# States of both scan directions side by side in four buffers and kept once, tokens transposed in whole banks, carried parts multiplied a step later

## The chip, the cores and the metric

One Trainium2 chip; the same program runs on 8 NeuronCores, each on its own data (two context sequences of 256 tokens and one latent sequence of 1024, 1536 tokens or 12 chunks of 128 per core). The metric is the device time of the slowest core, in microseconds (us).

## The reference

Two layers. The stage that the change touches is the bidirectional Mamba-2 scan of layer 0, chunk by chunk, for 4 groups of 4 heads with 64 channels and a state of 128:

```python
acs = jnp.cumsum(dt * a_neg, axis=2)
lmat = jnp.exp(jnp.where(tril[:, :, None, None], seg, -jnp.inf))
cb = jnp.einsum("bcign,bcjgn->bcijg", cm, bm)
y_diag = jnp.einsum("bcijg,bcijgr,bcjgrp->bcigrp", cb, lmat, xdt)
decay_end = jnp.exp(acs[:, :, -1:] - acs)
chunk_states = jnp.einsum("bcjgn,bcjgr,bcjgrp->bcgrpn", bm, decay_end, xdt)
chunk_decay = jnp.exp(acs[:, :, -1])
def step(h, inp):
    dec, st = inp
    return h * dec[..., None, None] + st, h
h_final, h_in = lax.scan(step, h0, (...chunk_decay..., ...chunk_states...))
y_off = jnp.einsum("bcign,bcigr,bcgrpn->bcigrp", cm, jnp.exp(acs), h_in)
...
y = yf + rev(yb) + a_d * xs;  y = y * silu(z);  y = y * rsqrt(mean(y^2 over the group) + eps) * a_norm_w
```

Around it: a projection of every token, a causal-like convolution of width 4 with SiLU, a Conformer branch, an output projection with LayerNorm, and a second layer (gMLP). None of that is changed.

## The kernel before

Every engine has its own instruction queue, written out by hand; semaphores tie the queues together (`of(...)` is the semaphore and value at which something is done, `up(...)` counts it). The stages follow one another: start and adaLN, the Conformer branch, the scan, the output projection with LayerNorm and the V tiles of layer 1, the gMLP, the last projection.

The scan stage is one loop over steps n = -13 to 50 in each of the five queues. Steps 0 to 47 are the 4 groups times 12 chunks (`g, i = n // 12, n % 12`); while group g is scanned, group a = g + 1 is prepared in the same steps (`a, st = n // 12 + 1, n % 12`). So twelve steps are a period. Preparing a group is: projections (`raw`, steps 11, 0 to 2, 4 to 6), convolution as 4 diagonal matmuls (`conv4`, steps 3 and 7), transposes to token order (`tokens`, steps 4, 5 and 8), the gate's projection (`gate_z`, steps 8 to 10), and the chunk states (`state`, steps 9 to 11 and 0 to 3 of the next period, by `states_at`).

PSUM has 8 banks. Banks 0 and 1 are a ring for projections, convolution, transposes, gate, carried exponents (E) and sums of squares; 2 and 3 hold exponents, 4 and 5 a block's within-chunk sums, 6 a carried product, 7 both the chunk products `cb` (once per block of 4 steps) and every state product S. `bank(b, what)` makes TensorE wait until the last content of bank b has been read.

A state step k handles one chunk of each direction. GpSimd weights x (`end_weights`, L1431), TensorE multiplies (S, L514), ScalarE copies the running state to bf16 for the scan (`h_in`, L822), VectorE decays the state in place (L1153, after that copy) and adds S from bank 7 (L1164), or copies it at a sequence's first chunk (L1161). S of step k+1 needs bank 7 free, so it waits for the add of step k.

One scan step n: TensorE makes exponents (`ex`, L531, with `cb`, L525, at a block's first step), ScalarE takes their exponential (L806), VectorE multiplies (L1184, with masks L1177 at a block's first step), TensorE sums at the next step (`chunk_y`, L563 and L557). TensorE also makes E (L540) and the carried product (`off`, L546, bank 6); ScalarE takes the exponential of E (L813), VectorE multiplies the two (`chunk_carried`, L1203), GpSimd adds the two directions (L1445). A block ends with a block sum (VectorE, L1210), the gate (GpSimd, L1452), squares (ScalarE, L831), their sum (TensorE, L571), a reciprocal root (ScalarE, L839 and L841) and the output (VectorE, L1218). SyncE writes that to ltD, reads the exponent rows (16 small transfers a block) and writes final states.

Before, within a step VectorE does the carried product of step n itself, behind the masks, weighted chunk products and token copies of n, and its state steps come last. ScalarE switches tables between SiLU and Exp in steps 3, 7, 8, 9 and 10 (1.28 us a load). `h_in` is held twice, for alternate groups.

## Time and profile before

| what | value |
|---|---|
| three runs, median | 1376.35 us (1375.05 and 1468.91 the others) |
| profiled execution, own time | 1382.68 us |
| its slowest core's span | 1380.8 us (cores 1367.9 to 1380.8) |
| around the span | 1.9 us |
| granted TensorE clock, mean of that core | 0.877 |
| scan stage, steps 0 to 47 | 426.7 us to about 872 us of the span |
| scan's last block and first transfers of the next stage | to about 905 us |

The profiled execution is the one that the terms below are taken from; the median is that of the unprofiled runs. A timeline row gives start, duration and instruction, and in brackets how long the engine had been idle and what released it. A row of groups gives how many instructions, their busy time, the mean of one in ns, and the idle time before them by releaser.

### The profile page before, as it was taken

Reading aid. Unit: us, or ns where it says so; the run is one execution under the profiler, and the core shown is the slowest. Engines: PE = TensorE matmul, PEld = TensorE weight load, DVE = VectorE, ACT = ScalarE, POOL = GpSimd, SP = SyncE. Lnnn points to the kernel's source line nnn. Section 1 sums busy time; section 2 is a strip of 40 time slices with the busy share of each in tenths; the row PEclk is TensorE's granted clock in tenths of the full one; section 3 lists DMA queues with packets and bytes.
Section 4 is the critical chain, followed back from the end, with each engine's and each line's share of the span. In section 5 each row is a group of like instructions: output and inputs, shape, how many; then the busy total and the mean of one; then the engine's idle time right before and its main releaser. Section 6 shows DMA issues by size and latency. Waiting matters only on the chain.

```text
span 1380.8 us, 18801 instructions; the slowest of 8 cores (1367.9 to 1380.8 us)
## 1 busy us (share of the span) xinstructions
PE 1016.4 (74%) x5715; PEld 490.9 (36%) x5715; DVE 705.9 (51%) x1071; ACT 468.8 (34%) x798; POOL 503.2 (36%) x450
## 2 busy tenths in 40 slices
PE   0476888965367666667667746478888899999995
PEld 0233445542123332223223312133444444444442
DVE  4134366431555445733653396254555655555675
ACT  2112223221464455436554644213333411111222
POOL 1006754742574136413731454233223200000376
PEclk9888899988688788779978955599999999999998
DMA  9936666687551101201010134483221973441143
GB/s 178 224 91 127 128 126 138 143 162 186 122 136 40 35 12 22 53 12 25 26 39 17 33 75 119 95 223 124 92 92 10 249 123 47 51 54 19 49 150 122
DMA packets 102958, 130.17 MB, mean 94 GB/s; under 512 B 42088, under 2 KB 85608, under 8 KB 98768
## 3 DMA queue, kind: packets, MB, share of 16 engines
q0 software_dynamic: 36032, 48.21, 23.1%
q1 hardware_dynamic: 66832, 80.78, 18.7%
q8 instruction: 50, 0.82, 0.2%
q14 instruction: 44, 0.36, 0.1%
HBM read 141.79 MB, written 35.38 MB: 128 GB/s over the span
## 4 chain that ended last, share of the span: by engine, by line
PE 51%; issue 12%; DVE 11%; DMA 9%; ACT 8%; POOL 6%; SPq 2%; DVEq 0%; POOLq 0%; ACTq 0%
PE ps L682 12%; PE ps L629 12%; PE ps L470 5%; PE ps L379 5%; DMA arena<-wbr 4%; PE ps L649 3%; POOL arena L1352 3%; PE ps L503 2%; DMA arena<-ada 2%; DMA arena<-ltD 2%; PE ps L531 1%; PE ps L403 1%; PE ps L484 1%; ACT arena L806 1%; ACT arena L813 1%
## 5 line engine op out<-in xcount | busy, mean ns | idle before, releaser
L629 PE MATMUL ps<-arena 128*128 128x512 bf16 x768 | 173.3, 385 | 19.4 <-DMA arena<-ltD 18.4
L682 PE MATMUL ps<-arena 128*128 128x512 bf16 x768 | 173.5, 378 | 3.5 <-DVE arena L1310 3.5
L379 PE MATMUL ps<-arena 128*128 128x512 bf16 x576 | 136.9, 395 | 24.5 <-DMA arena<-wbr 16.4
L1510 POOL TENSOR_TENSOR arena<-arena 128x1024 f32<-128x1024 f32 x24 | 56.8, 2367 | 194.9 <-ACT arena L903 194.9
L629 PEld LDWEIGHTS ps<-arena 128*128 128x128 bf16 x768 | 75.9, 99 | 115.4 <-issue 26.4
L470 PE MATMUL ps<-arena 128*128 128x512 bf16 x384 | 114.0, 461 | 4.0 <-DVE arena L1110 2.8
L1061 DVE SCALAR_TENSOR_TENSOR arena<-arena,ps 128x256 bf16<-128x256 f32 (+1 forms) x32 | 57.3, 1883 | 109.8 <-ACT arena L732 103.4
L1184 DVE SCALAR_TENSOR_TENSOR arena<-arena 128x512 bf16<-128x512 f32 x96 | 69.0, 759 | 85.7 <-ACT arena L806 83.4
L682 PEld LDWEIGHTS ps<-arena 128*128 128x128 bf16 x768 | 72.5, 97 | 83.5 <-issue 3.6
L649 PE MATMUL ps<-arena 128*128 128x512 bf16 x384 | 88.5, 383 | 17.0 <-ACT arena L918 17.0
L1445 POOL TENSOR_TENSOR arena<-arena 128x512 f32<-128x512 f32 x24 | 31.1, 1296 | 177.8 <-DVE arena L1203 165.6
L379 PEld LDWEIGHTS ps<-arena 128*128 128x128 bf16 x576 | 57.0, 101 | 99.0 <-issue 40.1
L1203 DVE TENSOR_TENSOR arena<-ps,arena 128x512 f32<-128x512 f32 x48 | 33.0, 688 | 104.5 <-ACT arena L813 62.1
L1352 POOL TENSOR_TENSOR arena<-arena 128x640 bf16<-128x640 f32 x64 | 84.4, 1369 | 0.0
L939 ACT ACTIVATE arena<-ps 128x512 f32<-128x512 f32 x48 | 28.8, 600 | 143.4 <-PE ps L682 143.4
L1318 DVE TENSOR_TENSOR arena<-ps,arena 128x512 f32<-128x512 f32 x48 | 33.3, 694 | 69.7 <-PE ps L682 63.3
L470 PEld LDWEIGHTS ps<-arena 128*128 128x128 bf16 x384 | 42.5, 115 | 71.3 <-issue 46.3
L1153 DVE TENSOR_TENSOR arena<-arena 128x256 f32<-128x256 f32 x72 | 64.4, 935 | 4.5 <-ACT arena L822 4.5
L1250 DVE TENSOR_TENSOR arena<-ps,arena 128x512 f32<-128x512 f32 x48 | 33.3, 693 | 65.0 <-PE ps L629 39.6
L1345 POOL DMA_DIRECT2D arena<-wug x16 | 14.1, 882 | 141.6 <-PE ps L673 121.3
L1431 POOL TENSOR_TENSOR arena<-arena 128x256 bf16<-128x256 bf16 x88 | 60.6, 714 | 13.0 <-PE ps L514 13.0
L514 PE MATMUL ps<-arena 128*128 128x256 bf16 x88 | 20.0, 316 | 61.1 <-DVE arena L1164 44.2
(190 smaller groups left out, 1790.4 us busy)
## 6 DMA issues: line engine op xcount, KB each, us to landing
arena<-ada POOLq DMA_DIRECT2D x12, 1024.0 KB, 10.9
arena<-xin SPq DMA_DIRECT2D x16, 512.0 KB, 14.0
arena<-wout POOLq DMA_DIRECT2D x8, 1024.0 KB, 12.5
arena<-wug POOLq DMA_DIRECT2D x16, 512.0 KB, 5.7
cD<-arena SPq DMA_DIRECT2D x8, 784.0 KB, 5.7
arena<-cD SPq DMA_DIRECT2D x8, 784.0 KB, 5.4
arena<-wbr POOLq DMA_DIRECT2D x8, 768.0 KB, 14.5
arena<-ltD SPq DMA_DIRECT2D x12, 512.0 KB, 4.3
```

Of the source, the lines that this page charges most:

```text
L379: m = e.matmul(b, w[:, k, j * 128:(j + 1) * 128], hT[:, k, tb * 512:(tb + 1) * 512], start=(k == 0), stop=(k == 7))
L470: m = e.matmul(b, S1[:, k, jt * 128:(jt + 1) * 128], hT[:, k, tb * 512:(tb + 1) * 512], start=(k == 0), stop=(k == 7))
L629: m = e.matmul(b, V[:, c, kt, :] if L_ else ltt[c % 3][:, kt, :], w[:, k, :], start=(kt == 0), stop=(kt == 15))
L649: m = e.matmul(b, hT[:, k, c * 128:(c + 1) * 128], wv[vb][:, k, :], start=(k == 0), stop=(k == 7))
L682: m = e.matmul(b, w[:, k, (1 - j) * 128:(2 - j) * 128], hT[:, k, tb * 512:(tb + 1) * 512], start=(k == 0), stop=(k == 7))
L1061: a = e.scalar_tensor_tensor(u[:, :, o:o + w // 8].rearrange("p q j -> p j q"), bA2[i % 2][:, so:so + w].rearrange("p (j q) -> p j q", q=8 ...
L1153: e.tensor_tensor(v464(hs[d][s]), v464(hs[d][s]), Etab[:, c, 1, hsl].unsqueeze(2).broadcast_to([128, 4, 64]), ALU.mult).then_inc(*up("dve_ ...
L1184: e.scalar_tensor_tensor(MT[d][i % 2], L[di].rearrange("p (r i) -> p r i", r=4), 1.0, CBm[d][:, q * 128:(q + 1) * 128].unsqueeze(1).broadc ...
L1250: e.tensor_tensor(otmp[nh], ps[bank_of[("out", L_, c, nh)]], gate_b[:, r, sl], ALU.mult).then_inc(*up("dve_out", "read", ("out", L_, c, nh)))
L1352: e.tensor_tensor(T2[ct % 2][:, g, :].rearrange("p (w c) -> p w c", c=16), wtab[:, ct * 8 + g, :].unsqueeze(2).broadcast_to([128, 40, 16]) ...
L1431: t = e.tensor_tensor(v464(xdd[k % 2][:, i, :]), v464(sets[g % 2]["x_tok"][:, o[k][1], :]), bc_p(wdd[:, o[k][1], hsl]), ALU.mult)
L1510: e.tensor_tensor(xt[c % 3], xh[c % 3], lnp["lng"], ALU.mult).then_inc(*up("pool_ln", "lnout_g", L_, c))
```

## The change

It does the following; the numbers of steps are those of a period.

- The running states of both directions lie side by side in one tile of 512 columns, in four such buffers in turn (`hs`); hs[3] takes the given start state. State step k reads buffer k-1 and writes buffer k: one decay of 512 columns and one add of 512 instead of two of 256 each. The decay waits for the ScalarE copy of two steps earlier (its target's last reader), not for that of one step earlier. The decay factors are gathered once into `Tdec` by 22 small copies in the branch stage.
- `h_in` is held once, ordered by k; ScalarE copies 512 columns at a time, at other steps (`copies_at`), and waits for the former group's carried products (step 3's and step 11's).
- States: two a step, at steps 9, 10, 11, 0, 1 and one at 2 (before: 1, 1, 2, 2, 2, 2, 1). The first of a step stands right behind the step's exponents on every engine, the second at its end.
- Token transposes fill a whole bank (8, then 4 tiles, two copies) instead of three times 4.
- VectorE multiplies the carried part of step n at the start of step n+1; block sum, gate, squares, sum of squares, reciprocal root and output move to steps 1, 1, 2, 3, 3, 4 behind their block's last step (before: 1, 1, 1, 2, 2, 3), the last two kinds of TensorE's and ScalarE's at or near a step's start. The reciprocal root has a buffer of its own.
- Final states are written at steps 10 and 11 instead of 0; block outputs to ltD at every fourth step together with the exponent rows. The loop has one step more.

```diff
+        chunk_at = lambda d, k: (order2 if d == "f" else order1)[k][1]
+        step_of = lambda d, c: [o[1] for o in (order2 if d == "f" else order1)].index(c)
+        state_at = lambda k: hs[{0: 0, 1: 1, 2: 0, 3: 2}.get(k, k % 2)]
+
         def states_at(n):
 
             a, st = n // 12 + 1, n % 12
-            if a < 4 and 9 <= st:
-                return [(a, k) for k in ((0,), (1,), (2, 3))[st - 9] if a >= 0]
-            if 1 <= a and st < 4 and a <= 4:
-                return [(a - 1, k) for k in (4 + 2 * st, 5 + 2 * st)]
+            if 0 <= a < 4 and 9 <= st:
+                return [(a, k) for k in (2 * (st - 9), 2 * (st - 9) + 1)]
+            if 1 <= a <= 4 and st < 3:
+                return [(a - 1, k) for k in (6 + 2 * st, 7 + 2 * st) if k < NT - 1]
             return []
+
+        def copies_at(n):
+
+            a, st = n // 12 + 1, n % 12
+            if 0 <= a < 4 and 9 <= st < 11:
+                return [(a, 2 * (st - 9) + 1)]
+            if 1 <= a <= 4 and st < 3:
+                return [(a - 1, k) for k in ((4, 5, 6, 7), (8, 9), (10, 11))[st]]
...
@@ -487,13 +503,13 @@
             def tokens(g, jt):
                 G = sets[g % 2]
                 src = G["xaT"][jt] if jt < 2 else G["BT"]
-                for cq in range(3):
-                    e.wait_ge(*of("conva", g, jt, cq))
-                    ring((0, 1), "tok", g, jt, cq)
-                    for j in range(4):
-                        c = cq * 4 + j
-                        m = e.transpose(psb[bank_of[("tok", g, jt, cq)]][:, j * 128:(j + 1) * 128], src[:, c * 128:(c + 1) * 128], cb16["ident"])
-                    m.then_inc(*up("pe_fill", "tok", g, jt, cq))
+                for half, cs in enumerate((range(8), range(8, NT))):
+                    ring((0, 1), "tok", g, jt, half)
+                    for c in cs:
+                        if c % 4 == 0:
+                            e.wait_ge(*of("conva", g, jt, c // 4))
+                        m = e.transpose(psb[bank_of[("tok", g, jt, half)]][:, c % 8 * 128:(c % 8 + 1) * 128], src[:, c * 128:(c + 1) * 128], cb16["ident"])
+                    m.then_inc(*up("pe_fill", "tok", g, jt, half))
 
             def gate_z(g, tb):
...
 
-            for n in range(-13, 51):
+            for n in range(-13, 52):
                 a, st = n // 12 + 1, n % 12
+                if n >= 7 and n % 4 == 3:
+                    block_squares((n - 7) // 12, (n - 7) % 12 // 4)
                 if 0 <= n < 48:
                     chunk_front(n)
+                for g, k in states_at(n)[0:1]:
+                    state(g, k)
                 if 0 <= a < 4:
                     if st == 0:
                         raw(a, 0, 1)
@@ -605,11 +624,9 @@
                     chunk_carried(n)
                 if 1 <= n <= 48:
                     chunk_y(n - 1)
-                if n >= 5 and n % 4 == 1:
-                    block_squares((n - 5) // 12, (n - 5) % 12 // 4)
                 if 0 <= a < 4 and st == 8:
                     tokens(a, 2)
...
-                        e.wait_ge(*(of("h0", g, d) if first else of("h", g, d, k - 1)))
-                        e.activation(h_in[g % 2][d][:, c, :], hs[d][s], AF.Copy).then_inc(*up("act_scan", "h_in_" + d, g, k))
-                        C.at[("h_in", g, k)] = C.at[("h_in_" + d, g, k)]
+            def hand_on(g, k):
+                if g and k == 1:
+                    e.wait_ge(*of("off", g - 1, 3))
+                elif g and k == 4:
+                    e.wait_ge(*of("off", g - 1, 11))
+                e.wait_ge(*(of("h0", g) if k == 4 else of("h", g, k - 1)))
+                e.activation(h_in[:, :, k, :], hs[3] if k == 4 else state_at(k - 1), AF.Copy).then_inc(*up("act_scan", "h_in", g, k))
 
...
                     chunk_carried(n)
-                for g, k in states_at(n):
-                    state(g, k)
-                if n >= 4 and n % 4 == 0:
-                    block_squares((n - 4) // 12, (n - 4) % 12 // 4)
-                if n >= 5 and n % 4 == 1:
-                    block_rstd((n - 5) // 12, (n - 5) % 12 // 4)
+                for g, k in copies_at(n):
+                    hand_on(g, k)
+                if n >= 6 and n % 4 == 2:
+                    block_squares((n - 6) // 12, (n - 6) % 12 // 4)
                 if 0 <= a < 4 and st in (8, 9, 10):
...
+                for i, d in enumerate("fb"):
+                    for k in range(NT - 1):
+                        t = e.tensor_copy(Tdec[:, k, :, 4 * i:4 * i + 4], Etab[:, chunk_at(d, k), 1, 16 * i:16 * i + 16].rearrange("p (g r) -> p g r", g=4))
+                t.then_inc(*up("dve_tables", "Tdec"))
 
...
+                    e.wait_ge(*of("tok", g, jt, half))
+                    pv = psb[bank_of[("tok", g, jt, half)]][:, 0:(cs.stop - cs.start) * 128].rearrange("p (j d) -> p j d", d=128)
+                    dst = G["x_tok"][:, cs, jt * 128:(jt + 1) * 128] if jt < 2 else G["B_tok"][:, cs, :]
+                    e.tensor_copy(dst, pv).then_inc(*up("dve_fill", "read", ("tok", g, jt, half)))
 
             def state(g, k):
-                if k == NT - 1:
-                    return
-                for i, (d, o) in enumerate((("f", order2), ("b", order1))):
-                    s, c, first, last = o[k]
-                    if not (first and s < 2):
-                        hsl = slice(16 * i + 4 * g, 16 * i + 4 * g + 4)
-                        e.wait_ge(*of("h_in_" + d, g, k))
-                        e.tensor_tensor(v464(hs[d][s]), v464(hs[d][s]), Etab[:, c, 1, hsl].unsqueeze(2).broadcast_to([128, 4, 64]), ALU.mult).then_inc(*up("dve_state", "dec", g, d, k))
-                e.wait_ge(*of("S", g, k))
-                for i, (d, o) in enumerate((("f", order2), ("b", order1))):
-                    s, c, first, last = o[k]
-                    pS = ps[7][:, i * 256:(i + 1) * 256]
-                    if first and s < 2:
-                        if g:
-                            e.wait_ge(*of("stored", g - 1, d, s))
-                        a = e.tensor_copy(hs[d][s], pS)
-                    else:
-                        e.wait_ge(*of("dec", g, d, k))
-                        a = e.tensor_tensor(hs[d][s], hs[d][s], pS, ALU.add)
-                    a.then_inc(*up("dve_state", "h", g, d, k))
-                C.at[("read", ("S", g, k))] = C.at[("h", g, "b", k)]
+
+                H = state_at(k)
+                if g and k in (1, 3):
+                    for d in "fb":
+                        e.wait_ge(*of("stored", g - 1, d, k // 2))
+                if k in (0, 2):
+                    if k == 2 or g:
+                        e.wait_ge(*(of("dec", g, 1) if k == 2 else of("h_in", g - 1, 11)))
+                    if k == 2:
+                        e.wait_ge(*of("h_in", g, 1))
+                    e.wait_ge(*of("S", g, k))
+                    e.tensor_copy(H.rearrange("p d x -> p (d x)"), ps[7]).then_inc(*up("dve_state", "h", g, k))
+                else:
+                    e.wait_ge(*of("h", g, k - 1))
+                    if k == 4:
+                        e.wait_ge(*of("h0", g))
+                    if k in (4, 6, 7, 8, 9, 10):
+                        e.wait_ge(*of("h_in", g, 3 if k == 4 else k - 1))
+                    for d in "fb" if k == 5 else ():
+                        e.wait_ge(*of("stored", g, d, 0))
+                    e.tensor_tensor(H.rearrange("p d (r q) -> p (d r) q", r=4), (hs[3] if k == 4 else state_at(k - 1)).rearrange("p d (r q) -> p (d r) q", r=4),
+                                    Tdec[:, k, g, :].unsqueeze(2).broadcast_to([128, 8, 64]), ALU.mult).then_inc(*up("dve_state", "dec", g, k))
+                    e.wait_ge(*of("S", g, k))
+                    e.wait_ge(*of("dec", g, k))
+                    e.tensor_tensor(H.rearrange("p d x -> p (d x)"), H.rearrange("p d x -> p (d x)"), ps[7], ALU.add).then_inc(*up("dve_state", "h", g, k))
+                C.at[("read", ("S", g, k))] = C.at[("h", g, k)]
 
             def chunk_front(n):
...
@@ -1217,26 +1241,29 @@
                         e.wait_ge(*of("ya", (B - 1) // 3, (B - 1) % 3, p))
                     e.scalar_tensor_tensor(yo[p], tp[B % 2][p], P("anormT", g * 2 + p, g * 2 + p + 1), rst, ALU.mult, ALU.mult).then_inc(*up("dve_scan", "yo", g, blk, p))
 
-            for n in range(-13, 51):
+            for n in range(-13, 52):
                 a, st = n // 12 + 1, n % 12
+                if 1 <= n <= 48:
+                    chunk_carried(n - 1)
+                if n >= 5 and n % 4 == 1:
+                    block_y((n - 5) // 12, (n - 5) % 12 // 4)
+                if n >= 8 and n % 4 == 0:
+                    block_out((n - 8) // 12, (n - 8) % 12 // 4)
                 if 0 <= n < 48:
                     chunk_front(n)
+                for g, k in states_at(n)[0:1]:
+                    state(g, k)
                 if a == 0 and 1 <= st < 9:
                     branch_scale(st - 1)
                 if 0 <= a < 4 and st in (4, 5):
                     tokens(a, st - 4)
                 if a == 0 and 3 <= st < 11:
                     branch_gate(st - 3)
-                if 0 <= n < 48:
-                    chunk_carried(n)
-                if n >= 4 and n % 4 == 0:
-                    block_y((n - 4) // 12, (n - 4) % 12 // 4)
                 if 0 <= a < 4 and st == 8:
                     tokens(a, 2)
-                for g, k in states_at(n):
+                for g, k in states_at(n)[1:2]:
                     state(g, k)
-                if n >= 6 and n % 4 == 2:
-                    block_out((n - 6) // 12, (n - 6) % 12 // 4)
+            block_out(3, 2)
 
 
```

Where the instructions stand now, at three places of the second period (steps n = 12 to 23, group 1 scanned while group 2 is prepared).

**TensorE, steps 0 and 1** (n = 12, 13). Before: L514 state products, L470 projection tiles, L525 chunk products, L531 exponents, L540 carried exponents, L546 carried products, L563 and L557 within-chunk sums. After, the same in that order: L529, L486, L540, L546, L555, L561, L578 and L572.

```order
L514 MATMUL ps<-arena 128x256 x4
L470 MATMUL ps<-arena 128x512 x8
L525 MATMUL ps<-arena 128x128 x4
L531 MATMUL ps<-arena 128x512 x2
L470 MATMUL ps<-arena 128x512 x16
L540 MATMUL ps<-arena 128x128 x4
L546 MATMUL ps<-arena 128x128 x4
L563 MATMUL ps<-arena 64x128 x8
L514 MATMUL ps<-arena 128x256 x4
L531 MATMUL ps<-arena 128x512 x2
```

```order
L529 MATMUL ps<-arena 128x256 x2
L486 MATMUL ps<-arena 128x512 x8
L540 MATMUL ps<-arena 128x128 x4
L546 MATMUL ps<-arena 128x512 x2
L529 MATMUL ps<-arena 128x256 x2
L486 MATMUL ps<-arena 128x512 x16
L555 MATMUL ps<-arena 128x128 x4
L561 MATMUL ps<-arena 128x128 x4
L578 MATMUL ps<-arena 64x128 x8
L529 MATMUL ps<-arena 128x256 x2
L546 MATMUL ps<-arena 128x512 x2
L529 MATMUL ps<-arena 128x256 x2
```

Two states in a row at a step's end became one right behind the exponents and one at the end, with the projection tiles between them.

**VectorE, steps 4 and 5** (n = 16, 17). Before: L1177 masks, L1184 weighted chunk products, L1143 token copies, L1203 carried product, L1210 block sum. After: L1227 carried product, L1242 block's output, L1203 masks, L1210 weighted chunk products, L1164 token copies, L1234 block sum.

```order
L1177 TENSOR_TENSOR arena<-ps,arena 128x512 x2
L1184 SCALAR_TENSOR_TENSOR arena<-arena 128x512 x2
L1143 COPY arena<-ps 128x4x128 x3
L1203 TENSOR_TENSOR arena<-ps,arena 128x512
L1210 TENSOR_TENSOR arena<-ps,arena 128x512 x2
L1184 SCALAR_TENSOR_TENSOR arena<-arena 128x512 x2
L1143 COPY arena<-ps 128x4x128 x3
```

```order
L1227 TENSOR_TENSOR arena<-ps,arena 128x512
L1242 SCALAR_TENSOR_TENSOR arena<-arena 128x512 x2
L1203 TENSOR_TENSOR arena<-ps,arena 128x512 x2
L1210 SCALAR_TENSOR_TENSOR arena<-arena 128x512 x2
L1164 COPY arena<-ps 128x8x128
L1164 COPY arena<-ps 128x4x128
L1227 TENSOR_TENSOR arena<-ps,arena 128x512
L1234 TENSOR_TENSOR arena<-ps,arena 128x512 x2
L1210 SCALAR_TENSOR_TENSOR arena<-arena 128x512 x2
L1164 COPY arena<-ps 128x8x128
L1164 COPY arena<-ps 128x4x128
```

The carried product and the output of the block before now stand ahead of the masks and the token copies.

**ScalarE, steps 2 and 3** (n = 14, 15). Before: L806 exponentials, L779 projection tile, L813 carried exponential, L822 hand-on copies, L790 conv SiLU. After: L823, L796, L830, L838 and L807 in that order, with L846 a block's squares and L854, L856 its reciprocal root.

```order
L806 ACTIVATE arena<-ps 128x512 x2
L779 ACTIVATE arena<-ps 128x512
L813 ACTIVATE arena<-ps 128x512
L822 ACTIVATE arena<-arena 128x256 x4
L806 ACTIVATE arena<-ps 128x512 x2
L790 ACTIVATE arena<-ps,arena 128x512 x6
L813 ACTIVATE arena<-ps 128x512
```

```order
L823 ACTIVATE arena<-ps 128x512 x2
L796 ACTIVATE arena<-ps 128x512
L830 ACTIVATE arena<-ps 128x512
L838 ACTIVATE arena<-arena 128x2x256 x2
L846 ACTIVATE arena<-arena 128x512 x2
L823 ACTIVATE arena<-ps 128x512 x2
L854 ACTIVATE arena<-ps,arena 128x512
L856 ACTIVATE arena<-arena 128x512
L807 ACTIVATE arena<-ps,arena 128x512 x6
L830 ACTIVATE arena<-ps 128x512
```

A block's squares end step 2, and its reciprocal root stands ahead of step 3's six SiLU.


## Rows read from the trace of the kernel before

**Rows 1.** Start:end, length, busy PE, PEld, DVE, ACT, POOL (count), clock, DMA share, GB/s

```profile
426.70:551.40 124.70, 84.75 (x498) 38.25 (x498) 59.60 (x99) 63.11 (x106) 47.76 (x57) 0.83 0.11 21
551.40:677.80 126.40, 84.35 (x507) 38.19 (x506) 64.11 (x103) 64.09 (x109) 49.92 (x54) 0.82 0.13 27
677.80:802.60 124.80, 82.08 (x500) 37.12 (x498) 63.21 (x103) 64.05 (x108) 43.20 (x49) 0.84 0.15 32
802.60:883.00 80.40, 44.03 (x261) 18.58 (x260) 55.63 (x86) 34.03 (x68) 39.45 (x42) 0.50 0.36 87
```

**Rows 2.** Who waited for whom, 551 to 803 us: total us, times, longest

```profile
PE ps L495 <- DVE arena L1143: 25.3, 6, 6.6
...
PE ps L514 <- DVE arena L1164: 22.7, 6, 5.5
...
PE ps L525 <- DVE arena L1164: 11.9, 3, 4.8
...
PE ps L514 <- DVE arena L1161: 7.5, 2, 3.8
```

**Rows 3.** TensorE's timeline in the second period

```profile
562.15 0.58 PE L514 MATMUL ps<-arena 128*128 128x256 bf16 x2 [5.48 <-DVE arena L1164]
...
563.63 5.61 PE L470 MATMUL ps<-arena 128*128 128x512 bf16 x16
...
574.15 0.72 PE L531 MATMUL ps<-arena 63*128 63x512 bf16 x2
...
608.31 0.60 PE L531 MATMUL ps<-arena 63*128 63x512 bf16 x2
...
651.68 0.60 PE L531 MATMUL ps<-arena 63*128 63x512 bf16 x2
...
665.03 3.62 PE L503 MATMUL ps<-arena 128*128 128x512 bf16 x16
```

**Rows 4.** Groups by line, 426.7 to 883 us: VectorE, ScalarE, GpSimd

```profile
L1184 DVE SCALAR_TENSOR_TENSOR arena<-arena 128x512 bf16<-128x512 f32 x96 | 69.0, 759 | 85.7 <-ACT arena L806 83.4 <-DVE arena L1177 1.5 <-PE ps L540 0.5
L1203 DVE TENSOR_TENSOR arena<-ps,arena 128x512 f32<-128x512 f32 x48 | 33.0, 688 | 104.5 <-ACT arena L813 62.1 <-PE ps L563 31.3 <-PE ps L531 11.0
L1218 DVE SCALAR_TENSOR_TENSOR arena<-arena 128x512 bf16<-128x512 f32 x24 | 18.5, 810 | 5.3 <-ACT arena L841 5.3
L1143 DVE COPY arena<-ps 128x512 bf16<-128x512 bf16 x27 | 10.6, 419 | 4.6 <-PE ps L495 4.6
...
L806 ACT ACTIVATE arena<-ps 128x512 f32<-128x512 f32 x96 | 52.2, 594 | 15.9 <-PE ps L531 13.7 <-DVE arena L1184 2.0
L790 ACT ACTIVATE arena<-ps,arena 128x512 bf16<-128x512 f32 x36 | 24.2, 690 | 8.9 <-PE ps L484 7.6 <-PE ps L481 1.3
L831 ACT ACTIVATE arena<-arena 128x512 bf16<-128x512 f32 x24 | 14.8, 628 | 46.8 <-POOL arena L1452 46.8
L806 ACT ACT_TABLE_LOAD x10 | 12.8, 1283 | 0.5 <-PE ps L531 0.3
L839 ACT ACTIVATE arena<-ps,arena 128x512 f32<-128x512 f32 x12 | 8.2, 686 | 22.0 <-POOL arena L1445 15.2 <-PE ps L563 5.4 <-PE ps L571 1.4
...
L1438 POOL TENSOR_TENSOR arena<-arena 128x512 bf16<-128x512 bf16 x46 | 49.6, 1080 | 17.9 <-PE ps L563 17.8
```

**Rows 5.** One line's instructions: the decays (duration min/median/max in ns)

```profile
L1153 DVE TENSOR_TENSOR arena<-arena x72: 408/806/2989, 418.9 to 832.0; 128x256 f32<-128x256 f32 x72
```

**Rows 6.** Timeline of VectorE in the branch stage, after the tables

```profile
242.18 0.17 DVE L993 TENSOR_TENSOR arena<-ps,arena 128x8 f32<-128x8 f32 x1 [1.34 <-PE ps L347]
...
246.54 2.42 DVE L1061 SCALAR_TENSOR_TENSOR arena<-arena,ps 128x256 bf16<-128x256 f32 x2 [2.17 <-ACT arena L732]
```

**Rows 7.** TensorE's timeline at the end of the scan

```profile
870.10 0.64 PE L563 MATMUL ps<-arena 128*64 128x128 bf16 x8
...
877.28 1.01 PE L571 MATMUL ps<-arena 128*128 128x512 bf16 x2 [4.85 <-ACT arena L831]
```

125 lines of the change are left out of this document (59 added, 66 removed).

## The prediction

> **What bounds the kernel now.** I read the stretches first: they show TensorE as the engine that the others are arranged around, and the scan stage as the place where it is idle. A period of twelve steps takes 124.7, 126.4 and 124.8 us; TensorE is busy 84 of these, ScalarE and VectorE about 64, GpSimd under 50, and the granted clock is 0.82 to 0.84 of full speed, so both levels, 2.4 and 1.2 GHz, occur [rows 1]. No engine is full: the period is a sum of hand-overs. Next, who waited for whom: in two periods TensorE waited 25.3 us for VectorE's token copies, and 22.7, 11.9 and 7.5 us for its state adds and copies, 67.4 together or 33.7 a period [rows 2]. Of 42 idle us that is the part that the change addresses. Last, the timeline, for what a wait costs afterwards: behind a 5.48 us wait 16 projection matmuls took 5.61 us, while 16 of the same size elsewhere took 3.62 [rows 3]. The clock had dropped after the idle time, so a long wait costs about 2 us more where projections follow it.
>
> The marks of the second period: 551.4, step 2's exponents at 574.15, step 5's at 608.31, step 9's at 651.68, the end at 677.8 [rows 1, 3]. So steps 0-1 take 22.8 us, 2-4 34.2, 5-8 43.4, 9-11 26.1.
>
> **Prices.** VectorE: two weighted products 1.4 us (0.69 to 0.76 each), carried product 0.69, masks 1.3 (same size as the carried product, twice), a block's output 1.6, token copy 0.42 for 512 columns, so an estimated 0.7 for 1024. ScalarE: two exponentials 1.2, a carried exponential 0.6, square 0.63, root 0.69 + 0.63, SiLU 0.69, table load 1.28. GpSimd: x weighting 1.1 [rows 4]. TensorE at full clock: 1.8 a projection tile (half of 3.62), and I estimate 0.55 for the exponents (0.60 with its tail), 0.9 for E, carried product and sum. **The decay of 512 columns** isn't in the trace. Below, it is no dearer than two of 256 at their shortest, 0.8; above, two at their median, 1.6; a two-input product of 512 columns takes 0.69 at best, and the mean decay of 256 is 0.95, 0.54 over its shortest [rows 4, 5]. I take 1.2 (0.69 + 0.54), since one instruction meets GpSimd once where two met it twice. An add of 512 is 0.69.
>
> **Steps 0 and 1.** The first state product is issued behind the exponents but waits until VectorE has read `cb` out of bank 7, and VectorE does carried product, block output and masks first: 0.7 + 1.6 + 1.3, started 0.5 before the step. Its wait is 2.0 us. Then two projection tiles, E, carried product and sum, to 7.8 us. The second state product needs the add of state 6, whose decay waits for ScalarE's copy of state 4, and that stands behind this step's own carried exponential: from E's end, 0.7 + 0.6 + 0.6 for exponential and two copies, decay 1.2, add 0.7: it comes at 11.8, a wait of 3.7. Step 1 pays 1.3 us for decay and add 7 and about 2 us of low clock, then nothing at its end: 9.2. Together 21.0 against 22.8. So the chain that the interleaving was to hide is hidden in step 1 and not in step 0.
>
> **Steps 2 to 4.** Step 2: the state product waits 2.0 for decay and add 9 (their copy follows E of step 1), then one tile: 6.2 against 9. Step 3 opens with the block's sum of squares, and the squares stand last in ScalarE's step 2, behind the copy of state 10, which needs decay, add and weighted products: TensorE waits 2.9. Then ScalarE has exponentials, root, table load, six SiLU, table load, carried exponential: 1.2 + 1.3 + 1.3 + 4.1 + 1.3 + 0.6 = 9.8, and TensorE's convolution moves at its pace: 12.8 for the step. Step 4: no `cb` wait any more (before, state 10 stood in front of it); but VectorE does carried product (from 1.8, when the exponential is ready), output, masks, weighted products and then the first token copy, which ends at 7.3. The projection that wants its bank waits 5.3, and runs partly at the low clock: 13.0. Together 32.0 against 34.2. The token wait of step 4 grows, since two instructions moved ahead of it, and the state wait ahead of it goes.
>
> **Steps 5 to 8.** Step 5: before, ScalarE's exponentials stood behind squares that waited for GpSimd's gate; the squares are now a step later and don't wait. VectorE: carried product, block sum 1.3, weighted products, copy: 4.7, so the wait is 3.6 and the step 10.7. Step 6 has no wait: 5.6. Step 7 opens with the sum of squares (1.4) and gets the root (1.3) in front of its table load: 11.2, before 9. Step 8: the token copy stands behind carried product, output, masks and products: wait 3.5, and the carried product waits 1.4 for its bank: 12.2, before 13.9. Together 39.7 against 43.4.
>
> **Steps 9 to 11.** The second state product of each waits for the first one's read, which stands behind the step's weighted products: 2.6, 3.1 and 3.6 us, covered by nothing on TensorE, since the gate's projection comes after it. With 1 to 2 us of low clock in all 27.5 against 26.1.
>
> A regular period is then 120.2, so -6.2 and -4.6 for the second and third, 126.4 and 124.8 before [rows 1]. The first period has no former block: no sum of squares and root in step 3 (-4.2), no output in steps 0 and 4 (-1.3, -1.4): 113.3 against 124.7, -11.4.
>
> **Group 3**, without preparation, runs at the low clock throughout, 0.50 [rows 1]. From 802.6 to the end of step 46's sums at 870.7 it takes 68.1 [rows 7]. By the same counting: steps 0 to 3 take 8.9, 6.4, 3.5 and 7.6 (before 31, so -4.7), and the eight others about 4.3 each, VectorE's 3.1 a step plus the squares' waits (-3.3). Together -8. SyncE's 16 transfers of exponent rows per four steps set a floor under that, which these 17 us of four steps stay above. The last block's chain (4.85 us until its squares [rows 7]) keeps its links: 0.
>
> **Small terms.** `Tdec`: 22 copies at about 0.17, the price of a tiny product, are 3.7 us on VectorE in a place where it next idles 2.17 [rows 6]: bounds 0 and +3.7, I take +1.5, since that idle time covers the rest. Token and state steps of group 0's preparation hide behind the branch's larger VectorE work: 0. Final states and outputs at new steps on SyncE, the added GpSimd waits for ltD: 0 to +1.5, since nobody on the path waits for them; I take 1.5. Queued behind the added GpSimd wait at the end is the first LayerNorm product, which comes over 15 us later.
>
> **Sum**: -11.4 - 6.2 - 4.6 - 8 + 1.5 + 1.5 = -27.2. The profiled execution's 1382.68 becomes 1355.5. The median of the runs is 0.46% below that execution, which gives 1349.3: I say 1350 us. About 2% is what a measurement of this kernel can tell from no change, and this is 1.9%.
>
> **A rule against the change.** The decays' 408 ns at best and 2989 at worst show something that holds them [rows 5]. The Trainium skill, page SBUF — State Buffer, section Who interferes with whom, says that VectorE and GpSimd share a port pair under an exclusive lock, and that a VectorE product with both inputs in SBUF blocks, or is blocked by, a GpSimd operation that reads SBUF for the whole instruction. By that rule the trace agrees: GpSimd's weightings (1.08 us) run in just these steps. The rule would let each of the five decays on the path (4, 5, 6, 7, 9) wait for a whole weighting, 1.8 instead of 1.2, 3 us a group and 12 in all: the sum would be -15.
>
> **Rivals.** *The waits really go* (0.18): half of the 33.7 us a period, because my waits of 3.7, 2.9, 5.3 and 3.6 assume queues that all run at TensorE's heels, while VectorE and ScalarE have a third of the period free [rows 1, 2]. Three periods -51, group 3 -8: 1324, or 1318 on the median's scale; 1305 if the clock rises too. Against it: each of these waits has a named instruction in front. *No gain in the periods* (0.22): the waits that I count come to 44 us a period, as much as before, and I charge the low clock 8 us where it took 10 to 14; if it takes as much, only group 3 and part of the first period gain: -12 to -8, 1366 to 1370. *Slower* (0.10): ScalarE paces TensorE. Squares and root, 2.6 us a block [rows 4], stand directly ahead of steps 3, 7 and 11; if each block then costs 2.6, a table load's 1.3 and 2 of low clock beyond my count, that is 17.7 a period, three periods +53 less 27: 1409, 1403 as a median. It decides from about 9 us a period. *The transforms do not act as said*: that states are still one chain through ScalarE's copy is true in steps 0 and 1 and is in the sum.
>
> **Chances.** Forecast 0.50 (1336 to 1363, half of it on either side of 2%), waits go 0.18, no gain 0.22, slower 0.10. Faster by over 2%: 0.25 + 0.18 = 0.43; slower by over 2%: 0.07 of the slower case; within: 0.50. The range runs from 1316, the near end of the first rival, to 1376, which takes in no gain and the bounds of the small terms.
>
> **What would show it.** Right: periods of about 113, 120 and 120 us and group 3 about 60; waits of TensorE for the decay chain of about 3.7 at step 0's end and none at step 1's; a token wait near 5 in step 4 and near 3.6 in step 5; convolution steps 3 and 7 longer, with waits before the sums of squares. Wrong: periods under 110, with the granted clock above 0.87; or token waits of 6 and more; or convolution waits for ScalarE over 5 us; decays at a mean over 1.5 us.

## The result, and the profile after

The changed kernel takes 1409.83 us as a median of four runs (1404.4 to 1411.94), against 1379.3 for four of the kernel before: ratio 1.020, 95% interval 1.016 to 1.023. It is slower, by 1.6 to 2.3%; the forecast was 1350, with 1316 to 1376 as its range. The profiled execution took 1411.94 us. In some executions of most of these kernels some cores are granted a lower clock and the time is longer (up to 1482.92 us for the kernel before); ratios leave the longest of these out, medians take all in.

All rows of this part are of core 3, the core of the rows ahead of the prediction (1380.8 us before, 1401.7 after). Its exponents start at 430.7, 558.0, 691.1 and 822.2 us, before at 426.7, 551.4, 677.8 and 802.6. The windows between, which answer to [rows 1]:

```profile
core 3: us, PE busy (x) PEld busy (x) DVE busy (x) ACT busy (x) POOL busy (x), PEclk, DMA share, GB/s
430.70:558.00 127.30, 86.94 (x499) 39.01 (x498) 57.80 (x76) 61.67 (x96) 52.16 (x54) 0.81 0.12 23
558.00:691.10 133.10, 89.53 (x508) 39.44 (x507) 62.89 (x81) 62.58 (x99) 54.22 (x54) 0.79 0.13 26
691.10:822.20 131.10, 86.36 (x500) 38.18 (x498) 60.99 (x80) 62.50 (x98) 47.04 (x47) 0.80 0.14 29
822.20:902.60 80.40, 42.65 (x257) 18.64 (x256) 63.57 (x70) 33.76 (x60) 42.00 (x35) 0.50 0.34 80
```

The periods grew by 2.6, 6.7 and 6.3 us, the granted clock fell from 0.82 to 0.79 in the second, and TensorE's busy time rose from 84.35 to 89.53 for the same work: time at 1.2 GHz. TensorE's idle time is 43.6 us in the second period (133.1 less 89.53) and was 42.05, so of the 6.7 us more 5.2 are busy time. Group 3 is unchanged. In medians over the eight cores the stretches compare like this (us; the last column is from step 47's exponents to the end):

| | start to step 0 | period 1 | 2 | 3 | group 3 | rest |
|---|---|---|---|---|---|---|
| before | 421.3 | 123.8 | 126.4 | 124.8 | 64.8 | 515.7 |
| after | 429.7 | 127.1 | 133.1 | 131.1 | 64.5 | 516.7 |

Lengths of the second period's steps, from one step's first exponents to the next's, 0 to 11:

```
before  11.3 11.5  9.0 15.6  9.5 14.7  5.8  9.0 13.9  9.3  7.6  9.2
after    9.9  9.5  9.5 10.5 14.2 13.5  7.2 10.3 15.1 11.1 11.7 10.7
```

Steps 0, 1 and 3 became shorter, as meant (8.5 us), steps 4 to 11 together longer (14.8), though step 5 alone is 1.2 shorter. TensorE's waits in the second and third period, which answer to [rows 2] (engine and line, who was waited for: sum, times, longest):

```profile
PE ps L486 <- DVE arena L1164: 22.0, 4, 6.0
PE ps L529 <- DVE arena L1191: 16.9, 6, 4.7
PE ps L529 <- DVE arena L1178: 14.2, 4, 3.6
PE ps L519 <- DVE arena L1164: 9.9, 2, 4.9
PE ps L586 <- ACT arena L846: 9.1, 4, 2.9
PE ps L529 <- POOL arena L1455: 4.4, 2, 2.2
...
PE ps L529 <- DVE arena L1203: 2.2, 2, 1.1
PE ps L540 <- DVE arena L1191: 1.1, 1, 1.1
```

Token copies (L1164) cost 31.9 us, before 25.3; state adds and copies (L1191, L1178) 31.1, before 42.1; the sums of squares wait 9.1 for ScalarE's squares. So the waits for state adds and copies gave 11.0 us in two periods; token copies and squares took 15.7. Nor are the 11.0 all gain: the state products wait 4.4 us for GpSimd's weighting (before 2.1) and 2.2 for the masks that read `cb`, which those of the kernel before did not, and all waits of the state products and `cb` together fell only from 44.2 to 38.8. What a wait drags along is in TensorE's timeline, which answers to [rows 3]:

```profile
605.35 5.40 PE L486 MATMUL ps<-arena 128*128 128x512 bf16 x16 [6.05 <-DVE arena L1164]
...
617.83 5.98 PE L486 MATMUL ps<-arena 128*128 128x512 bf16 x16 [4.97 <-DVE arena L1164]
...
651.32 6.30 PE L519 MATMUL ps<-arena 128*128 128x512 bf16 x16 [4.93 <-DVE arena L1164]
...
663.22 0.38 PE L529 MATMUL ps<-arena 128*128 128x256 bf16 x2 [3.51 <-DVE arena L1178]
663.44 5.30 PE L519 MATMUL ps<-arena 128*128 128x512 bf16 x16
...
673.98 0.58 PE L529 MATMUL ps<-arena 128*128 128x256 bf16 x2 [3.58 <-DVE arena L1178]
674.36 5.06 PE L519 MATMUL ps<-arena 128*128 128x512 bf16 x16
...
686.84 0.58 PE L529 MATMUL ps<-arena 128*128 128x256 bf16 x2 [4.72 <-DVE arena L1191]
687.22 3.62 PE L486 MATMUL ps<-arena 128*128 128x512 bf16 x8
```

Sixteen projection matmuls take 3.62 us at 2.4 GHz. Behind these waits they take 5.06 to 6.30, in part at 1.2 GHz, and the last row has 8 in 3.62, all of it at 1.2 GHz. Why the copies were late, on VectorE and GpSimd in step 4 and the step after:

```profile
598.84 0.69 DVE L1227 TENSOR_TENSOR arena<-ps,arena 128x512 f32<-128x512 f32 x1 [9.20 <-ACT arena L830]
599.44 2.41 DVE L1242 SCALAR_TENSOR_TENSOR arena<-arena 128x512 bf16<-128x512 f32 x2
601.78 1.28 DVE L1203 TENSOR_TENSOR arena<-ps,arena 128x512 f32<-128x512 f32 x2
603.30 1.30 DVE L1210 SCALAR_TENSOR_TENSOR arena<-arena 128x512 bf16<-128x512 f32 x2 [0.25 <-DVE arena L1203]
604.51 1.02 DVE L1164 COPY arena<-ps 128x1024 bf16<-128x1024 bf16 x2
...
613.91 3.17 DVE L1210 SCALAR_TENSOR_TENSOR arena<-arena 128x512 bf16<-128x512 f32 x2
617.00 1.01 DVE L1164 COPY arena<-ps 128x1024 bf16<-128x1024 bf16 x2
```

```profile
599.67 1.63 POOL L1469 TENSOR_TENSOR arena<-arena 128x512 f32<-128x512 f32 x1 [1.43 <-DVE arena L1227]
...
613.60 2.93 POOL L1476 TENSOR_TENSOR arena<-arena 128x512 f32<-128x512 f32 x2 [0.86 <-DVE arena L1234]
```

The copy waited from 599 on behind carried product, output, masks and weighted products. The output took 2.41 us while GpSimd summed, the weighted products 3.17 beside its gate and 1.30 alone. The rows of GpSimd name what started it: the carried product (L1227) and the block sum (L1234), which the change put just ahead of these VectorE instructions. The groups by line, answering to [rows 4], show it as a whole: weighted products 1068 ns against 759, outputs 1207 against 810, decays (512 columns now) 889 at the mean [rows 5].

```profile
L1210 DVE SCALAR_TENSOR_TENSOR arena<-arena 128x512 bf16<-128x512 f32 x96 | 98.8, 1068 | 86.9 <-ACT arena L823 84.5 <-DVE arena L1203 2.0 <-PE ps L578 0.2
L1242 DVE SCALAR_TENSOR_TENSOR arena<-arena 128x512 bf16<-128x512 f32 x24 | 28.0, 1207 | 5.8 <-ACT arena L856 5.8
L1187 DVE TENSOR_TENSOR arena<-arena 128x512 f32<-128x512 f32 x36 | 32.0, 889 | 26.1 <-ACT arena L838 23.3 <-DVE arena L1191 1.8 <-DMA hbo<-arena 0.4
```

### The profile page after: what moved, and what is told of

Same layout as the page of the kernel before. It is cut to its first block, busy times and chain, and to the rows that moved or that the text cites. A ratio compares the mean times of both kernels' runs of the same rounds, so it can differ in the third digit from the quotient of the medians.

```text
span 1410.1 us, 18557 instructions; the slowest of 8 cores (1393.4 to 1410.1 us)
## 1 busy us (share of the span) xinstructions
PE 1039.3 (74%) x5715; PEld 498.7 (35%) x5715; DVE 715.2 (51%) x1001; ACT 463.6 (33%) x758; POOL 519.8 (37%) x444
## 4 chain that ended last, share of the span: by engine, by line
PE 55%; DVE 14%; DMA 9%; issue 8%; ACT 7%; POOL 4%; SPq 1%; DVEq 1%; ACTq 0%; POOLq 0%
PE ps L699 12%; PE ps L646 12%; PE ps L486 6%; PE ps L395 6%; PE ps L519 4%; PE ps L666 3%; DVE arena L1210 3%; DMA arena<-wbr 3%; DMA arena<-ada 2%; PE ps L500 2%; POOL arena L1379 2%; DVE arena L1242 2%; PE ps L419 2%; DMA arena<-ltD 2%; PE ps L546 1%
## 5 line engine op out<-in xcount | busy, mean ns | idle before, releaser
L646 PE MATMUL ps<-arena 128*128 128x512 bf16 x768 | 174.7, 387 | 18.9 <-DMA arena<-ltD 17.2
L699 PE MATMUL ps<-arena 128*128 128x512 bf16 x768 | 176.4, 383 | 3.5 <-DVE arena L1337 3.5
L395 PE MATMUL ps<-arena 128*128 128x512 bf16 x576 | 138.2, 398 | 28.1 <-DMA arena<-wbr 15.0
L486 PE MATMUL ps<-arena 128*128 128x512 bf16 x384 | 117.0, 472 | 37.4 <-DVE arena L1164 34.7
L1210 DVE SCALAR_TENSOR_TENSOR arena<-arena 128x512 bf16<-128x512 f32 x96 | 98.4, 1064 | 86.8 <-ACT arena L823 84.1
L1462 POOL TENSOR_TENSOR arena<-arena 128x512 bf16<-128x512 bf16 x48 | 53.6, 1117 | 213.5 <-PE ps L578 210.3
L666 PE MATMUL ps<-arena 128*128 128x512 bf16 x384 | 88.1, 382 | 17.3 <-ACT arena L933 17.3
L1227 DVE TENSOR_TENSOR arena<-ps,arena 128x512 f32<-128x512 f32 x48 | 33.0, 687 | 106.6 <-ACT arena L830 69.0
L1455 POOL TENSOR_TENSOR arena<-arena 128x256 bf16<-128x256 bf16 x88 | 71.0, 828 | 28.2 <-PE ps L529 28.2
L486 PEld LDWEIGHTS ps<-arena 128*128 128x128 bf16 x384 | 44.0, 117 | 102.7 <-issue 78.6
L519 PE MATMUL ps<-arena 128*128 128x512 bf16 x192 | 64.2, 508 | 19.7 <-DVE arena L1164 19.7
L529 PE MATMUL ps<-arena 128*128 128x256 bf16 x88 | 20.4, 321 | 71.8 <-DVE arena L1191 34.4
L1345 DVE TENSOR_TENSOR arena<-ps,arena 128x512 f32<-128x512 f32 x48 | 33.3, 694 | 72.2 <-PE ps L699 72.2
L500 PE MATMUL ps<-arena 128*128 128x512 bf16 x128 | 40.9, 460 | 37.3 <-ACT arena L807 36.2
L1372 POOL DMA_DIRECT2D arena<-wug x16 | 14.1, 881 | 144.4 <-PE ps L690 121.3
```

Source lines behind the costliest of these rows:

```text
L395: m = e.matmul(b, w[:, k, j * 128:(j + 1) * 128], hT[:, k, tb * 512:(tb + 1) * 512], start=(k == 0), stop=(k == 7))
L486: m = e.matmul(b, S1[:, k, jt * 128:(jt + 1) * 128], hT[:, k, tb * 512:(tb + 1) * 512], start=(k == 0), stop=(k == 7))
L500: m = e.matmul(b, diagA[:, jt * 4 + k, :], rawpad[jt % 2][:, o:o + 512], start=(k == 0), stop=(k == 3))
L519: m = e.matmul(b, S2[:, k, j * 128:(j + 1) * 128], hT[:, k, tb * 512:(tb + 1) * 512], start=(k == 0), stop=(k == 7))
L646: m = e.matmul(b, V[:, c, kt, :] if L_ else ltt[c % 3][:, kt, :], w[:, k, :], start=(kt == 0), stop=(kt == 15))
L666: m = e.matmul(b, hT[:, k, c * 128:(c + 1) * 128], wv[vb][:, k, :], start=(k == 0), stop=(k == 7))
```

## The experiments

"Ratio" is to the kernel before, run beside it on the same chip, with its 95% interval. I had three theories. *Order*: what stands in VectorE's queue in front of token copies and state adds. *Contention*: VectorE and GpSimd stretch each other. *ScalarE*: its squares and root pace TensorE. Diffs are against the changed kernel unless said otherwise; line numbers in rows are those of each run's own kernel. The times of day that some expectations give are of core 5, which makes the same steps some 5 us later than core 3.

**Token copies first.** Only VectorE's queue:

```diff
                     chunk_carried(n - 1)
+                if 1 <= a < 4 and st in (4, 5, 8):
+                    tokens(a, st - 4 if st < 8 else 2)
                 if n >= 5 and n % 4 == 1:
                     block_y((n - 5) // 12, (n - 5) % 12 // 4)
```

> The changed kernel, but VectorE copies the tokens of groups 1 to 3 right behind the former step's carried product, ahead of block sum, block output, masks and weighted products (steps 4, 5, 8). Theory order (what stands in front of the copies on VectorE costs the time): in the changed kernel's second period TensorE waits 6.05, 4.96 and 4.93 us for these copies, which could start at 605.8, 619.1 and 652.7 instead of 610.8, 623.3 and 656.8; so the waits fall to about 1.1, 0.8 and 0.9, 13 us a period in three periods, 39 us, and up to 3 us a period more at the higher clock: 1410 becomes 1361 to 1371. Rival contention (VectorE and GpSimd hold each other up in the weighted products and block outputs, 3.17 us for a pair that takes 1.3 alone): the slow instructions stay and are only behind the copies now, so the next hand-over waits for them: less than 15 us, 1395 to 1410. Rival ScalarE (its squares and root pace the convolution steps): no change in steps 3 and 7, where the time would be, 1400 to 1410.

1360.84 us, ratio 0.986 (0.983 to 0.989): 49 us less than the changed kernel, at the far end of the 39 to 49 that order expected and far outside what contention (1395 to 1410) or ScalarE (1400 to 1410) did. TensorE's timeline of the same steps:

```profile
587.64 3.61 PE L486 MATMUL ps<-arena 128*128 128x512 bf16 x16 [0.97 <-DVE arena L1164]
...
594.09 3.61 PE L486 MATMUL ps<-arena 128*128 128x512 bf16 x16 [0.72 <-DVE arena L1164]
...
621.00 3.61 PE L519 MATMUL ps<-arena 128*128 128x512 bf16 x16 [0.72 <-DVE arena L1164]
```

Steps 4, 5 and 8 fell from 14.2, 13.5 and 15.1 us to 7.3, 6.9 and 8.2: 20.4, of which 13.5 are the waits and 6.9 the three times 16 projections, back at 2.4 GHz. But 9 to 11 rose by 3.5 (13.6, 12.8, 10.6): the period is 116.2. Contention was still there (a pair of weighted products took 3.19 us) and stood behind step 5's token copies instead of ahead of them.

**Second state product last.** In TensorE's queue only, `for g, k in states_at(n)[1:2]: state(g, k)` moved behind `gate_z` and `raw(a + 1, 0, 0)`.

> The changed kernel, but TensorE issues the second state product of steps 9, 10 and 11 behind the gate's projection (steps 9, 10) or the next group's first projection (step 11) instead of ahead of it; the other queues are unchanged. Theory order: the waits of 3.51, 3.58 and 4.72 us ahead of these products, 11.8 a period, are covered by 3.6 and 1.8 us of projection at full clock; what is left is about 0.5 for each hand-over to the next state: 9 us a period in three periods and about 5 in the preparation of group 0, 32 in all, 1373 to 1385. Rival contention or ScalarE: the decay and add start no earlier than before, since VectorE reaches them behind the weighted products, which come late for their own reasons; the wait moves to the next step's state product: less than 10 us, 1400 to 1410.

1411.93 us, ratio 1.022 (1.019 to 1.025): order's 1373 to 1385 failed, and the rivals' "the wait moves" was right. Step 9 fell from 11.1 to 6.0 us, and step 0 of the next group rose from 9.9 to 14.8. TensorE there:

```profile
690.40 0.39 PE L540 MATMUL ps<-arena 128*128 128x128 bf16 x4 [1.01 <-DVE arena L1191]
690.73 0.60 PE L546 MATMUL ps<-arena 63*128 63x512 bf16 x2
694.53 0.59 PE L529 MATMUL ps<-arena 128*128 128x256 bf16 x2 [3.20 <-DVE arena L1203]
694.91 6.25 PE L486 MATMUL ps<-arena 128*128 128x512 bf16 x16
```

The last state now holds bank 7 when `cb` wants it, the masks come later, and behind 3.20 us of waiting 16 matmuls take 6.25. The second state's wait for VectorE did not go with its new place on TensorE; it moved.

**Block work back**: the carried product at its own step, block sum, gate, squares, their sum, root and output at steps 1, 1, 1, 2, 2, 3 behind their block's last as before, on all engines and SyncE; paired states and whole banks stay.

```diff
-                if n >= 7 and n % 4 == 3:
-                    block_squares((n - 7) // 12, (n - 7) % 12 // 4)
...
                     chunk_y(n - 1)
+                if n >= 5 and n % 4 == 1:
+                    block_squares((n - 5) // 12, (n - 5) % 12 // 4)
```

> The changed kernel with its paired states and whole-bank tokens, but carried product, block sum, gate, squares, their sum, root and output in the steps and places of the kernel before, on all engines and in SyncE's queue. Theory order: the token copies of steps 4 and 5 again stand behind the weighted products alone; of the misses by step (1.2, 2.8 and 2.9 us in steps 4, 5 and 8 a period) most goes: 6 us a period less the 2 us that the block's chain gains in steps 3 and 7 when it is later, 1395 to 1402. Theory contention: GpSimd's sums and gate no longer start beside the block output and weighted products, whose means fall from 1064 and 1207 ns towards 759 and 810: 96 and 24 of them, 0.3 to 0.4 us each, a third of it on the path: 1390 to 1398. Rival: the states alone are the loss (steps 9 to 11 and the preparation of group 0): it stays within 5 of 1410.

1402.9 us, ratio 1.017 (1.014 to 1.019): the later block work costs 7 us here. None of the three ranges has that, order (8 to 15) and the rival (at most 5) missing by little and contention (12 to 20) by more. The interval overlaps that of the changed kernel, and the median of the eight cores is 5 us apart in the profiled executions (1401.8 and 1396.9).

**Banks alone**, on the kernel before: `for half, cs in enumerate((range(8), range(8, NT)))` in `tokens` of TensorE and VectorE.

> The kernel before, with only the token transposes and copies in whole banks (8 tiles, then 4, instead of three times 4). Theory order: the first copy is 0.69 instead of 0.42 us and releases a whole ring bank for the next projection at the same time as the second copy did; a third of the copies' instructions goes. 1376 to 1384, within 4 of the kernel before (1379.3). Rival: the whole-bank transposes wait for twice the SiLU output before they can hand over, and the change's loss in steps 4, 5 and 8 (7 us a period) comes from there: 1395 to 1400.

1387.86 us, ratio 1.005 (1.002 to 1.008): a loss of 3 to 12 us, between the two theories. In the second period steps 4 and 5 took 11.4 and 15.4 us against 9.5 and 14.7.

**Copies first on the kernel before**: in steps 4 and 5 `tokens` ahead of `chunk_front(n)`, in step 8 ahead of `block_y`.

> The kernel before, with one thing moved on VectorE: the token copies of groups 1 to 3 stand ahead of the step's masks and weighted products (steps 4, 5), and in step 8 ahead of the block sum. Theory order: the order of VectorE's queue at the token copies costs, whatever else the change does. The kernel before waits about three times a period 4.2 us for them; if each falls to 1 us that is 9.6 a period and 1 to 3 us of clock: 30 to 38 in three periods, 1341 to 1350. Rival: the gain of the same move in the changed kernel (49 us) is what the change itself had spoilt (its deferred carried product and block output ahead of the copies), and the kernel before has little to gain there: 1370 to 1382.

1372.39 us (1360.26 to 1382.74), ratio 0.983 (0.971 to 0.996): in the rival's range (1370 to 1382) and not in order's. It helps without the change too (the core medians of its periods are 117.2, 121.3 and 118.5, 18 us less in all), but about 30 of the 49 us of the same move in the changed kernel are what the change had spoilt.

**Copies first, block work back** (both edits above).

> The kernel with paired states, whole-bank tokens and the block's work at its old steps (1402.9), with the token copies ahead of masks and weighted products. Against the changed kernel with the copies first (1360.8) it tells what the later carried product and block work are worth once they don't stand in front of the copies. Theory order: the 7 us that they cost in the changed kernel were token waits, so they cost nothing here or gain 2 us a period in the convolution steps: 1361 to 1370. Rival: the later block work costs for another reason too (ScalarE's root ahead of the table load, GpSimd's sum beside the output): 1350 to 1357.

1369.73 us, ratio 0.987 (0.980 to 0.994). With the copies out of its way the later block work gains 9 us instead of costing 7. The two ratios (0.987 here, 0.986 with the later block work) are too wide to show it; the median of the eight cores in the profiled executions does (1364.0 and 1353.3).

**States spread.** Copies first, and the old numbers of states a step for groups 1 to 3:

```diff
-                return [(a, k) for k in (2 * (st - 9), 2 * (st - 9) + 1)]
+                return [(a, k) for k in ((0,), (1,), (2, 3))[st - 9]]
...
-                return [(a - 1, k) for k in (6 + 2 * st, 7 + 2 * st) if k < NT - 1]
+                return [(a - 1, k) for k in (4 + 2 * st, 5 + 2 * st) if k < NT - 1]
```

> The changed kernel with the copies first (1360.8), and the state steps of groups 1 to 3 spread as in the kernel before: 1, 1, 2 in steps 9 to 11 and 2, 2, 2, 1 in steps 0 to 3, instead of 2, 2, 2 and 2, 2, 1; ScalarE's copies of them a step later; group 0 as it was. Theory chain: a second state product in a step waits for the first one's add, which stands on VectorE behind the step's weighted products, and these wait for ScalarE's exponentials behind a table load and SiLU: 4.96 us in the step that has it at 644.79 in that kernel, followed by the projection at the low clock. Steps 9 and 10 lose that wait: 4 to 5 us each; step 3 gets a state product whose add stands before the next block's product in the same bank: +1 to +4. So 5 to 8 us a period, 1336 to 1346. Rival: the wait only moves (as it did when the second product went behind the projection): 1356 to 1366.

1330.82 us, ratio 0.959 (0.952 to 0.965): faster than both kernels, and 30 less than with the copies first alone, more than expected. Its three periods together:

```profile
434.10:745.50 311.40, 235.04 (x1498) 111.28 (x1497) 178.63 (x231) 186.41 (x291) 149.37 (x151) 0.90 0.15 32
```

103.8 a period at clock 0.90. TensorE's busy time is 78.3 a period where it was 87.6 in the changed kernel: 9 of the 27 us by which a period is shorter are clock.

**GpSimd's sums thin.**

```diff
-                e.tensor_tensor(t, t, t2, ALU.add)
+                e.tensor_tensor(t[:, 0:8], t[:, 0:8], t2[:, 0:8], ALU.add)
```

and the gate alike: this kernel leaves out 504 of the 512 columns of the carried sum and of the gate.

> The changed kernel, but GpSimd's sum of the two directions and its gate work on 8 of 512 columns (the other columns of the carried sum and the gate are left out), with every wait and signal in place. Theory contention (these stretch what VectorE does at the same time: a pair of weighted products 3.17 us beside the gate against 1.3, a block output 2.41 beside the sum against 1.5): steps 4, 5 and 8 lose 0.9, 1.9 and 1.8 us of what stands in front of the token copies, 4.6 a period, 14 in all and some clock: 1385 to 1396. Were contention the whole of the loss: 1350 to 1365. Rival: GpSimd's other work (its weighting of x and of the states) or VectorE itself sets these lengths: 1404 to 1410, with the mean of the weighted products above 1.0 us as now.

1387.38 us, ratio 1.005 (1.000 to 1.010), 22 us less than the changed kernel and in contention's range (1385 to 1396). VectorE's groups from 550 to 805 us, of the changed kernel and of this one:

```profile
L1210 DVE SCALAR_TENSOR_TENSOR arena<-arena 128x512 bf16<-128x512 f32 x47 | 47.2, 1043 | 55.4 <-ACT arena L823 54.3 <-DVE arena L1203 1.0
L1242 DVE SCALAR_TENSOR_TENSOR arena<-arena 128x512 bf16<-128x512 f32 x12 | 14.5, 1249 | 0.0
```

```profile
L1210 DVE SCALAR_TENSOR_TENSOR arena<-arena 128x512 bf16<-128x512 f32 x46 | 34.9, 798 | 47.6 <-ACT arena L823 46.0 <-DVE arena L1203 1.5
L1242 DVE SCALAR_TENSOR_TENSOR arena<-arena 128x512 bf16<-128x512 f32 x12 | 8.4, 746 | 0.0
```

So most of the stretching comes from GpSimd's sums and gate. Step 5 fell by 2.6 us, step 8 by 2.0, and group 3 by 9.6, the part I had not foreseen. The 22 us hold the shorter chains of the block as well as the contention; the run doesn't part them.

**States spread alone**: the same diff of states on the changed kernel, copies left behind.

> The changed kernel with one thing undone, the state steps of groups 1 to 3 at the old numbers (1, 1, 2 in steps 9 to 11, then 2, 2, 2, 1); the token copies stay behind output, masks and products. Theory chain: with the copies first the same edit took 1360.8 to 1330.8. If the two places are independent it takes the same 30 off 1409.8: 1376 to 1384. Rival: the early states also moved the last state out of step 3, in front of whose add the next block's product had stood; with the copies behind everything in step 4 that product comes later too and the token wait grows by it: 1388 to 1400.

1376.47 us, ratio 0.998 (0.997 to 0.999): 33 less, as 30 with the copies first: the two causes are nearly independent.

**Block work back, states spread**, then the same **with the copies first**, then **the pairing alone** (every state at the end of its step on TensorE and VectorE).

> Paired states and whole-bank tokens, the block's work and carried product at their old steps, and the state steps at the old numbers: of the change only the pairing (one decay and one add of 512 columns, four buffers, h_in once) is left beside the whole banks (1387.9 alone). Theory chain: the pairing itself saves VectorE instructions and the wait for ScalarE's last copy; the 15 us that the states cost in the kernel of 1402.9 came from two of them in steps 9 to 11: 1366 to 1380. Rival: the pairing costs by itself (a decay of 512 columns held by GpSimd, one h_in that waits for the former group): 1390 to 1403.

> The last of eight combinations: copies first, states spread, the block's work and carried product at their old steps. Known so far: old blocks, states 2-2-2 in steps 9 to 11: 1402.9, with copies first 1369.7; old blocks, states spread: 1398.9. Theory GpSimd (with the block's gate at the old step, the weighting of the state's x stands on GpSimd behind the gate and behind the next x, so a state product right behind the exponents waits 6.97 us for it in step 1): that wait stays when the copies move, so the three-way best is out of reach: 1360 to 1370, 30 us and more above the later block work with the same states and copies (1330.8). Rival: the three edits add up, and the block's place is worth 10 us as it was with the states 2-2-2: 1338 to 1345.

> The kernel of 1398.9 (paired states in old numbers a step, whole-bank tokens, block's work at its old steps), with every state product, decay and add back at the end of its step, on TensorE and VectorE, as in the kernel before: of the change only the pairing itself and the banks are left. Theory GpSimd: the 36.8 us that TensorE waited in two periods for GpSimd's weighting came from the place right behind the exponents; at the end of a step the weighting is long done. Then the pairing costs nothing or gains: 1372 to 1388. Rival: the pairing itself is dear (decays of 512 columns beside GpSimd, a single h_in): 1394 to 1402.

1398.92 (1.014, 1.012 to 1.016), 1359.56 (0.985, 0.979 to 0.990) and a ratio of 1.001 (0.995 to 1.007; median 1392.47 beside 1389.86 for the kernel before). The first was 19 us above the range that the chain theory gave, and in that of its rival, the cost of pairing itself, which the last of the three then refuted. Its TensorE waited for GpSimd's weighting (L1462) in two periods, and in step 1 of one:

```profile
PE ps L537 <- POOL arena L1462: 36.8, 10, 7.0
...
572.31 0.59 PE L537 MATMUL ps<-arena 128*128 128x256 bf16 x2 [6.97 <-POOL arena L1462]
572.69 6.29 PE L494 MATMUL ps<-arena 128*128 128x512 bf16 x16
```

With the states back at the end of a step that wait fell to 2.2 us in all. So pairing and banks together are within 0.7% of the kernel before. Below that figure lie two parts of opposite sign, which the core medians show. The scan starts at 430.5 us, 9.2 later than before; its periods take 120.1, 125.3 and 121.9 us and group 3 61.0, together 11.5 less than before and 18 less than with the banks alone (124.3, 131.1, 126.3 and 64.6). The pairing does gain in the scan, and the late start takes most of it back.

The place right behind the exponents cost 1.3% with GpSimd's gate at its old step (1.014 against 1.001). With the gate a step later TensorE waited 7.7 us for the weighting in two periods instead of 36.8 (states spread alone): that is what the later block work is good for. Whether that place then gains over a step's end, no run shows. The combinations of the three edits (us):

| copies | block work | states 2, 2, 2 in steps 9 to 11 | 1, 1, 2 |
|---|---|---|---|
| behind | old steps | 1402.9 | 1398.9 |
| behind | later | 1409.8, the change | 1376.5 |
| first | old steps | 1369.7 | 1359.6 |
| first | later | 1360.8 | 1330.8 |

**Diagonals ahead of the gate**, GpSimd's queue in step 9, on the kernel of 1330.8.

> The kernel of 1330.8 (copies first, states spread), with GpSimd's 16 diagonal products for the next group ahead of the block's gate in step 9 instead of behind it. There TensorE waits 4.47 us in step 10 for the weighted x of the state, which stands behind gate 2.50, diagonals 4.94 and two weightings, while GpSimd idles 4.70 before the gate. Theory order: that wait goes, 4.5 us and some clock in the preparations of groups 2 and 3 (and in front of group 0 where it applies): 1316 to 1325. Rival: the diagonals then run beside VectorE's block output, masks and products in step 8 and stretch them as the gate did: 1326 to 1334.

1332.33 us, ratio 0.966 (0.962 to 0.970): no gain in the time, as the rival had it (1326 to 1334). The wait of 4.47 fell to 0.47 and step 10 from 12.3 us to 9.0, but output and weighted products in step 8 took 2.33 and 2.45, and steps 8 and 9 gave 2.1 back, by the stretching that the rival named.

**Tdec later**, on the kernel of 1330.8: the 22 copies moved from `tables_wdd` to VectorE's idle time ahead of its scan loop.

> The kernel of 1330.8 (copies first, states spread), with the 22 copies into Tdec moved on VectorE from the middle of the branch to behind the branch's statistics, where VectorE idles 19.41 us. In every kernel with paired states the scan starts 9 to 12 us later (median of the eight cores 429.7 to 434.5 us, against 419.3 to 421.3 in the kernel before and the one with banks alone), and the copies took 8.55 us in a place where a gate's product waited behind them. Theory Tdec: about 5 of the 9 to 12 us go: the scan starts at 425 to 428, and the time is 1323 to 1328. Rival: TensorE catches up after the copies anyway and the late start is group 0's two states a step in steps -3 to -1: start 430 to 433, 1328 to 1333.

Ratio 0.966 (0.959 to 0.973), median 1340.66, above both expected ranges. In the profiled execution cores 0, 1, 4 and 5 were granted 0.891 to 0.899 of the clock, like those of the kernel of 1330.8, and the other four 0.870 to 0.875, so the time of the slowest core does not tell what the move is worth. On cores 0, 1, 4 and 5 the scan starts at 424.1 us (median), and at 431.6 in the kernel of 1330.8. The copies in the changed kernel (core 3, with who worked and who waited), and here (core 0):

```profile
241.32 8.56 DVE L1071 COPY arena<-arena 128x16 f32<-128x16 f32 x22
...
238.48 10.52 POOL L1379 TENSOR_TENSOR arena<-arena 128x640 bf16<-128x640 f32 x8
...
252.27 4.00 PE L395 MATMUL ps<-arena 128*128 128x512 bf16 x9 [5.06 <-DVE arena L1082]
```

```profile
325.84 1.79 DVE L1250 COPY arena<-arena 128x16 f32<-128x16 f32 x22
```

8.56 us beside GpSimd's products, 1.79 alone. The move takes away 7.5 of the 10.3 us by which the scan of that kernel starts later than before; for the changed kernel, which starts 8.4 us later and has the same 22 copies in the same place, about 7 is my estimate.

## Why the prediction was wrong, step by step

The step that failed is the charge for the low clock: the prediction put it at 8 us a period, and it took 19.9. In the second period (marks as in the prediction; idle time and low clock of TensorE as explained below):

| steps | predicted | measured | off by | idle | low clock |
|---|---|---|---|---|---|
| 0-1 | 21.0 | 19.4 | -1.6 | 4.8 | 3.2 |
| 2-4 | 32.0 | 34.2 | +2.2 | 12.4 | 4.6 |
| 5-8 | 39.7 | 46.1 | +6.4 | 14.2 | 6.8 |
| 9-11 | 27.5 | 33.5 | +6.0 | 12.2 | 5.3 |
| period | 120.2 | 133.1 | +12.9 | 43.6 | 19.9 |

- **The low clock, the failed step.** The 120.2 hold "the waits that I count come to 44 us a period" and "I charge the low clock 8 us", which leaves 68.2 for TensorE's work at full clock. The last column comes from laying the granted clock of the trace over TensorE's busy stretches and counting half of what is busy at 1.2 GHz. Measured: 43.6 us idle, 19.9 of low clock and 69.6 of work; in the kernel before 42.1, 14.1 and 70.3. So the waits were right in sum and the work nearly so, and 12 of the 13 us are the one term. The prediction had the cost in its own rows, 2 us for 16 projections behind a wait, but charged it behind few of the waits: for steps 9 to 11 "1 to 2 us of low clock in all", where the rows above give 1.7, 1.4 and 1.8, 4.9. With the copies first the period's idle time is 32.1 and the low clock takes 13.9; with the states spread as well, 26.4 and 9.3.
- **Steps 4, 5 and 8.** The prediction named "carried product (from 1.8, when the exponential is ready), output, masks, weighted products and then the first token copy" and priced output 1.6 and products 1.4, the means of before. The output took 2.41 us in step 4 and 2.42 in step 8, the products 3.17 in step 5 and 2.16 in step 8. Waits of 5.3, 3.6 and 3.5 became 6.05, 4.97 and 4.93, 3.5 more in all. Its listed sign "token waits of 6 and more" came true. Removing them, and what hung on them, was worth 49 us.
- **Steps 9 to 11.** "Covered by nothing on TensorE" was right; 2.6, 3.1 and 3.6 were 3.51, 3.58 and 4.72, 2.5 more in all. The runs with the states spread put these steps at 30 to 33 us.
- **Steps 2, 3, 6 and 7.** That the sum of the waits came out in spite of these 6 us is luck: the prediction let ScalarE pace the convolution steps 3 and 7, and TensorE idled only 0.8 and 1.1 us in them. They took 10.5 and 10.3 us, not 12.8 and 11.2, but in part because the marks are the exponents: the sum of squares stands ahead of these, so its waits (2.88 and 1.67) fall in steps 2 and 6. Steps 2 and 3 together took 20.0 against 19.0 predicted, 6 and 7 17.5 against 16.8. The rival *slower*, in which ScalarE paces TensorE beyond that, did not happen: the time came out near its 1403 by another mechanism.
- **Steps 0 and 1** were right or better: the state product at step 0's end waited 3.25 us, predicted 3.7. The state chain did shrink.
- **The first period** was to lack what a former block costs, 6.9 us. It took 127.3 us on core 3 where 113.3 was forecast, with steps 4 to 11 nearly as long as in the second (92.3 and 93.8).
- **Group 3**, forecast 8 us shorter, stayed. Its steps 0 to 3 took 8.8, 10.1, 9.1 and 3.0 us, predicted 8.9, 6.4, 3.5 and 7.6. The other steps did not become shorter either; their VectorE pace of 3.1 us a step was priced without GpSimd, and thinner sums took 9.6 us off group 3.
- **Tdec**: forecast 1.5, measured about 7, from 0.17 us a copy where it took 0.39 beside GpSimd. The 0.17 of [rows 6] was a product with one input in PSUM, another kind of instruction.

In medians of the eight cores the forecast of -27.2 became +27.0. Of these 54 us the three periods make 14.7, 12.9 and 10.9, group 3 7.7 and the start 6.9. One sum in the rivals is off: -12 to -8 on the median's scale is 1364 to 1368, not 1366 to 1370.

The prediction tested the shared port on the decays alone, where it mattered least: 889 ns at the mean against the 1.2 us taken. The Trainium skill, page SBUF — State Buffer, section Who interferes with whom, names two kinds of VectorE instruction that collide with GpSimd: those with two SBUF inputs against GpSimd's reads, and copies in a two-port mode, one fully blocked by the other. The trace agrees on weighted products and outputs, which have two SBUF inputs (1043 to 798 and 1249 to 746 ns when GpSimd's sums were thin), and the 22 copies (8.56 and 1.79 us) fit the second kind, though no trace tells in which mode they ran.

Open: how much of the 22 us of the thin sums is contention and how much the shorter chain; why whole banks alone cost 3 to 12 us; the last 1 to 3 us of the late start; what the pairing would gain without it.

## What to carry to other kernels

When an edit moves work into an in-order queue, look first at whom the instructions behind it serve: here the copy that frees a bank for TensorE belonged in front, and four lines were worth 49 us. Price an instruction by who will run beside it at its new place, not by its mean at the old one; and add to every wait on the bounding engine what its work costs at the lower clock afterwards: here the waits were right in sum, and the clock was the miss. Test parts together and apart: the later block work cost 7 us, gained 9, or gained 22 to 29, depending on what stood around it.

## What was unexpected

Twenty-two copies of 16 columns took 8.56 us beside eight GpSimd products and 1.79 us alone, nearly five times.

The length of the last wait alone did not tell the clock of what followed. Sixteen projection matmuls took 3.61 us behind a wait of 0.97, 5.40 behind 6.05, and 6.34 behind one of only 2.98, in TensorE's timeline of the kernel with the copies first:

```profile
626.67 0.39 PE L561 MATMUL ps<-arena 128*128 128x128 bf16 x4 [0.97 <-DVE arena L1227]
627.76 0.38 PE L572 MATMUL ps<-arena 128*128 128x512 bf16 x1 [0.22 <-DVE arena L1234]
...
631.46 0.58 PE L529 MATMUL ps<-arena 128*128 128x256 bf16 x2 [2.98 <-DVE arena L1178]
631.83 6.34 PE L519 MATMUL ps<-arena 128*128 128x512 bf16 x16
```

There the short scan products and two further waits had come between the last projection (ended 624.6) and this one, and the state products themselves took 0.58 us for two, as behind the waits of 3.58 and 4.72 in the changed kernel, and not the 0.38 of the one at 663.22.
